# The seams around the seven-product feed-forward layers of a two-layer encoder, reordered, and the third weight sum made by an adding transfer

## Chip, core and metric

The kernel runs on one core of one Trainium2 chip. The metric is the device time of one launch in microseconds (us). The kernel is hand-scheduled: every engine (TensorE, VectorE, ScalarE, POOL and the queue SP that issues most transfers) has its own instruction list in program order, and semaphores are all that ties them together.

## What is computed

Cut to what matters, for 512 tokens of 1024 features in float32:

```python
for l in range(2):
    x = x + 0.5 * swiglu(rms_norm(x, g[0]), ffn_w_in[l, 0], ffn_w_out[l, 0])
    h = rms_norm(x, g[1])
    x = x + (s5_mixer(h, ...) if l == 0 else mla_attention(h, k_shared, v_shared, ...))
    x = x + 0.5 * swiglu(rms_norm(x, g[2]), ffn_w_in[l, 1], ffn_w_out[l, 1])
    if l == 0:
        k_shared, v_shared = shared_kv(x, ...)
return rms_norm(x, final_norm)
```

`swiglu` multiplies by a 1024 x 5632 matrix, takes silu(gate) * up over 2816 hidden features, and multiplies by a 2816 x 1024 matrix. There are four of them. The first (called FFN0A) is done plainly in two stages. The other three, FFN0B (after the S5 mixer), FFN1A (first of layer 1) and FFN1B (last), are in what the change calls the unit form.

## The kernel before

All matrices are split into a high and a low float32r part, and every product is three matmuls: low times high, high times low, high times high (`three`, lines 2388 to 2390). ScalarE makes the high part by a copy (`slots_hi`, line 1341), VectorE the low part by subtracting it from the raw weights (`slots_lo`, line 1956).

**The unit form.** A feed-forward layer has 22 hidden tiles of 128, in two parts of 11. Tile 0 is a plain pair: gate and up by ordinary products (`plain_pair`). Tiles 1 to 21 are units: the 2x2 blocks of weights [A11 A12; A21 A22] (gate/up by the two halves of the input features) and of inputs (two token halves) are multiplied with seven products in place of eight. For that, POOL makes four sums of weight blocks for each unit: `sum1` (line 1008), `sum2` (1019), `sum4` (1024) and `sum3` (1013), and VectorE makes the sums of inputs T1 to T4 once for each layer (`t_sums`, lines 1974 to 1977), from which `t_hi` (ScalarE, 1372) and `t_lo` (VectorE, 1982) make the two parts. A unit's seven products need four splits: (u, 1) is A12 and A11, (u, 2) is S1 and S2, (u, 3) is S4, (u, 4) is S3 and A22. TensorE's order in the block of unit u is 5(u), 1(u), 7(u-1), 2(u), 6(u), 4(u-1), 3(u): products 7 and 4 of a unit stand in the next unit's block, and split (u, 4) is needed last. In the last unit of a part they stand behind the third and the sixth tile of the first output product.

Between its products TensorE waits for copies that ScalarE takes of the banks: `copy_fifth` (1377), `copy_first` (1384), `copy_first_and_sixth` (1389). VectorE adds them in (`gate_sum` 1996, `up_second` 2012), scales (`gate_scale` 2006), multiplies (`gate_up` 2023) and splits the hidden tile (`unit_g_lo` 2029).

**Order.** SP waits on counters of finished products and then loads the next weights into 14 slots of 4 KB per partition (`w_slots`); the first pair has slots 10 to 13 among them. The order of splits is the list `SPLIT`, and ScalarE and VectorE follow it word for word in `first_units`, `units` and `last_unit`.

**Seams.** Before each unit-form layer there is a seam: the last tiles of the stage before (gated-unit tiles of the mixer, `glu`; output tiles and the K/V product for FFN1A; the attention's output product, `WO`, for FFN1B) update x, ScalarE scales it (`product_input`, 1364) and squares it for the norm, VectorE makes the low part (`product_lo`, 1965), the sums T and their splits. TensorE runs the plain pair as the inputs come, then the sum of squares by tokens (`sums_by_tokens`), then unit 1. The reciprocal root of the norm, `root_by_tokens` (1405) on ScalarE, is spread over partitions by TensorE (`spread`).

## Time and profile before

| | |
|---|---|
| median of 3 runs | 1779.38 us (1778.65 to 1780.81) |
| profiled execution, its own time | 1781.4 us |
| its span, first to last instruction | 1779.6 us |
| mean granted TensorE clock | 0.989 of full speed |
| TensorE busy | 1718.1 us, 97% of the span |
| VectorE, ScalarE, POOL busy | 1284.6, 809.3, 721.1 us |
| moved by DMA | 256.84 MB |

TensorE is busy for nearly the whole span, so the time is its work, plus its idle gaps, plus what is lost where it runs at less than the full clock. Engine busy times of the others say little by themselves: what counts is where TensorE waits for them.

### The profile page before, as it was taken

The numbers are of one execution on the slowest core, as the hardware profiler recorded it, in microseconds if no ns is written. First come the engines' busy times: TensorE is split into PE (matmuls) and PEld (weight loads), VectorE is DVE, ScalarE is ACT, GpSimd is POOL, SyncE is SP. The second block draws the span as 40 slices with busy tenths as digits, with TensorE's granted clock in tenths as the row PEclk, the third lists the DMA queues.
The fourth block names the chain that finished last, engine by engine and source line by source line (L and its number), as shares of the span: only waits on it lengthen the run. The fifth ranks groups of instructions, "written<-read, shape, count | busy, mean of one in ns | idle before, by whom it ended". The sixth has DMA issues, their size and how long they took to land.

```text
span 1779.6 us, 27059 instructions
## 1 busy us (share of the span) xinstructions
PE 1718.1 (97%) x10875; PEld 1508.5 (85%) x10875; DVE 1284.6 (72%) x1427; ACT 809.3 (45%) x1248; POOL 721.1 (41%) x528
## 2 busy tenths in 40 slices
PE   9999999998997999999989999999999899999998
PEld 6888887877887988998879989998877699889986
DVE  7878898648577874896679857874874788648853
ACT  6342233347345542554355523543574465325542
POOL 8997273025034652551145305731200356027501
PEclk9999999999998999999999999999999899999999
DMA  6364556698324543564335534652410245435541
GB/s 201 119 172 130 172 152 173 208 314 277 121 78 126 177 142 101 178 180 140 94 96 181 176 107 139 192 161 71 142 36 24 78 150 183 130 125 178 167 127 57
DMA packets 116268, 256.84 MB, mean 144 GB/s; under 512 B 26064, under 2 KB 36432, under 8 KB 115120
## 3 DMA queue, kind: packets, MB, share of 16 engines
q1 hardware_dynamic: 105088, 239.41, 43.3%
q0 software_dynamic: 2592, 13.51, 2.3%
q10 hardware_dynamic: 8464, 2.20, 0.5%
q8 instruction: 87, 1.43, 0.3%
q14 instruction: 37, 0.30, 0.1%
HBM read 232.01 MB, written 23.07 MB: 143 GB/s over the span
## 4 chain that ended last, share of the span: by engine, by line
PE 78%; DVE 10%; ACT 4%; DMA 4%; issue 3%; SPq 1%; POOL 0%; DVEq 0%; ACTq 0%; POOLq 0%
PE bank L2388 25%; PE bank L2389 25%; PE bank L2390 25%; DVE w_slots L1956 2%; DMA w_slots_raw<-wout 1%; DVE w_split L1717 1%; PE bank L2853 1%; DVE h_products L1965 1%; DMA w_slots_raw<-wunit 1%; PE bank L2832 1%; ACT w_slots L1341 1%; DVE g_split L1731 0%; DMA s_y<-u_and_y 0%; ACT w_split L1136 0%; DMA x_res<-xT 0%
## 5 line engine op out<-in xcount | busy, mean ns | idle before, releaser
L1956 DVE TENSOR_TENSOR w_slots<-w_slots_raw,w_slots 128x1024 fp32r<-128x1024 f32 (+1 forms) x324 | 450.9, 1423 | 169.6 <-ACT w_slots L1341 123.1
L2388 PE MATMUL bank<-h_products,w_slots 128*128 128x256 f32 (+1 forms) x1812 | 522.9, 289 | 32.9 <-DVE x_res L2315 8.4
L2389 PE MATMUL bank<-h_products,w_slots 128*128 128x256 f32 (+1 forms) x1812 | 519.7, 287 | 0.0
L2390 PE MATMUL bank<-h_products,w_slots 128*128 128x256 f32 (+1 forms) x1812 | 519.5, 287 | 0.0
L2388 PEld LDWEIGHTS bank<-h_products,w_slots 128*128 128x128 f32 x1812 | 349.1, 193 | 42.9 <-issue 14.1
L1341 ACT ACTIVATE w_slots<-w_slots_raw 128x1024 fp32r<-128x1024 f32 (+1 forms) x324 | 300.2, 966 | 158.1 <-DMA w_slots_raw<-wout 118.8
L2389 PEld LDWEIGHTS bank<-h_products,w_slots 128*128 128x128 f32 x1812 | 349.2, 193 | 2.1
L2390 PEld LDWEIGHTS bank<-h_products,w_slots 128*128 128x128 f32 x1812 | 349.1, 193 | 2.1
L1717 DVE TENSOR_TENSOR w_split<-w_raw,w_split 128x1024 fp32r<-128x1024 f32 x98 | 163.5, 1677 | 96.3 <-ACT w_split L1136 95.6
L2388 PE MATMUL bank<-g_tiles,w_slots 128*128 128x512 f32 (+1 forms) x539 | 208.2, 386 | 0.0
L2389 PE MATMUL bank<-g_tiles,w_slots 128*128 128x512 f32 (+1 forms) x539 | 207.6, 385 | 0.0
L2390 PE MATMUL bank<-g_tiles,w_slots 128*128 128x512 f32 (+1 forms) x539 | 207.3, 385 | 0.0
L1008 POOL TENSOR_TENSOR w_slots_raw<-w_slots_raw 128x512 f32<-128x512 f32 x63 | 110.4, 1752 | 203.0 <-DMA w_slots_raw<-wunit 202.7
L2388 PE MATMUL bank<-h_split,w_split 128*128 128x512 f32 x432 | 170.7, 395 | 3.5 <-DVE gate L1729 2.2
L2389 PE MATMUL bank<-h_split,w_split 128*128 128x512 f32 x432 | 168.3, 390 | 0.0
L2390 PE MATMUL bank<-h_split,w_split 128*128 128x512 f32 x432 | 168.3, 390 | 0.0
L1136 ACT ACTIVATE w_split<-w_raw 128x1024 fp32r<-128x1024 f32 x98 | 102.4, 1055 | 137.8 <-PE bank L2390 116.8
L1019 POOL TENSOR_TENSOR w_slots_raw<-w_slots_raw 128x512 f32<-128x512 f32 x63 | 87.2, 1385 | 139.4 <-DMA w_slots_raw<-wunit 122.2
L995 POOL TENSOR_TENSOR sq_sum<-sq_sum,sq 128x512 f32<-128x512 f32 x20 | 28.2, 1411 | 270.2 <-ACT sq L1155 164.1
L1013 POOL TENSOR_TENSOR w_slots_raw<-w_slots_raw 128x512 f32<-128x512 f32 x63 | 95.4, 1515 | 65.1 <-DMA w_slots_raw<-wunit 64.6
L2388 PE MATMUL bank<-g_split,w_split 128*128 128x512 f32 x304 | 118.6, 390 | 0.2 <-DVE g_split L1932 0.2
L2390 PEld LDWEIGHTS bank<-g_tiles,w_slots 128*128 128x128 f32 x539 | 101.3, 188 | 20.3
(362 smaller groups left out, 2800.4 us busy)
## 6 DMA issues: line engine op xcount, KB each, us to landing
w_slots_raw<-wunit SPq DMA_DIRECT2D x189, 512.0 KB, 3.8
w_raw<-wstream SPq DMA_DIRECT2D x98, 512.0 KB, 4.0
w_slots_raw<-wout SPq DMA_DIRECT2D x66, 512.0 KB, 4.1
w_slots_raw<-wunit SPq DMA_DIRECT2D x63, 256.0 KB, 4.3
op_slot<-s_ops SPq DMA_DIRECT2D x5, 2048.0 KB, 11.2
s_ops<-ops_out SPq DMA_DIRECT2D x16, 512.0 KB, 3.2
op_slot<-s_ops POOLq DMA_DIRECT2D x3, 2048.0 KB, 13.9
s_ops<-c_pow POOLq DMA_DIRECT2D x8, 512.0 KB, 5.3
```

The source lines that it names most:

```text
L995: nc.gpsimd.tensor_tensor(ACC[:], ACC[:], SQ[:, k % 2, :], ALU.add).then_inc(s_sum, 1)
L1008: tt(raw(u, S1), raw(u, S1), WR[:, unit_slot(u, S1), 0, :], ALU.add).then_inc(s_sums, 1)
L1013: tt(raw(u, S3), raw(u, S3), WR[:, unit_slot(u, S3), 0, :], ALU.add).then_inc(s_sum3, 1)
L1019: tt(raw(u, S2), raw(u, S1), raw(u, A11), ALU.add).then_inc(s_sums, 1)
L1136: nc.scalar.activation(W[:, r, 0, :], RAW[:, r, :], ACT.Copy).then_inc(s_hi, 1)
L1341: nc.scalar.activation(slots(False, key, 0), slots(True, key, 1), ACT.Copy).then_inc(s_whi, 1)
L1717: tt(W[:, r, 1, :], RAW[:, r, :], W[:, r, 0, :].bitcast(F32), ALU.subtract).then_inc(s_lo, 1)
L1956: tt(slots(False, key, 1), slots(True, key, 1), slots(False, key, 0).bitcast(F32), ALU.subtract).then_inc(s_wlo, 1)
L1965: stt(h8(False, s, j, 1, e, 2), X[:, k, :], col(GAINS[s] + k), h8(False, s, j, 0, e, 2).bitcast(F32), ALU.mult, ALU.subtract).then_inc(s_p ...
L2388: mm(bank, hi, x_hi, start=start, stop=True, skip_group_check=True)
L2389: mm(bank, hi, x_lo, start=False, stop=True, skip_group_check=True)
L2390: return mm(bank, lo, x_hi, start=False, stop=True, skip_group_check=True)
```

## The change

1. The third sum of each unit (63 in all) is made no more by POOL. SP loads the two blocks A11' (columns 512 to 1023) and A22 (1536 to 2047) with one 512 KB transfer where it had one of 512 KB and one of 256 KB, and POOL then issues a transfer of 256 KB that adds columns 1024 to 1535 onto the first block in place. ScalarE waits for that transfer's semaphore.
2. Slots: four more (14 to 17), placed ahead of the others, for the first pair of FFN0B and FFN1B; in FFN0B odd and even units change places. SP loads pairs and unit 1 earlier.
3. Orders: in the last unit of a part split (u, 4) comes ahead of the second output pack, and output pack 3 behind the unit. In the seams the input sums come earlier in VectorE's list (the first of the four, `t_first`, a tile earlier), POOL's adds for unit 2 wait for the last input split, and K/V runs tile by tile over both its column packs in place of pack by pack.
4. The root and its table load are moved in ScalarE's first units; `spread` moves from the end of unit 1 to behind product 1 of unit 2.

```diff
-PAIR_SLOTS = (10, 12)
+PAIR_SLOTS = ((14, 16), (10, 12), (14, 16))
...
-                SPLIT += [("out", s, part, 0), ("out", s, part, 1), ("out", s, part, 2), ("unit", s, u, 4), ("out", s, part, 3)]
+                SPLIT += [("out", s, part, 0), ("unit", s, u, 4), ("out", s, part, 1), ("out", s, part, 2)]
...
             def load_sum3(s, u):
 
-                a = unit_slot(u, S3)
-                sp.dma_start(WR[:, a, :, :], unit_weights(s, u)[:, 512:1536].rearrange("p (q n) -> p q n", q=2)
+                a = unit_slot(s, u, S3)
+                sp.dma_start(WR[:, place(a):place(a) + 2, 1, :], unit_weights(s, u).rearrange("p (q n) -> p q n", q=4)[:, 1::2, :]
                              ).then_inc(s_ld[a], 16)
-                sp.dma_start(WR[:, a + 1, 1, :], unit_weights(s, u)[:, 1536:2048]).then_inc(s_up_in[u % 2], 16)
...
             def sum3(s, u):
 
                 loaded(s, u, S3)
-                tt(raw(u, S3), raw(u, S3), WR[:, unit_slot(u, S3), 0, :], ALU.add).then_inc(s_sum3, 1)
+                pool.dma_start(raw(s, u, S3), wunit[units_before(s, u)][:, 1024:1536], accum_op=ALU.add
+                               ).then_inc(s_sum3[u % 2], 16)
...
             def first_units(s):
 
-                sum3(s, 1)
+                pool.wait_ge(s_t_lo, 4 * s + 4)
                 sum1(s, 2)
-                pool.wait_ge(s_prod, DONE["pair", s, 0])
+                if s == FFN1A:
+                    pool.wait_ge(s_prod, DONE["pair", s, 0])
                 sum2(s, 2)
                 sum4(s, 2)
+                sum3(s, 1)
...
-            for k in range(1, 7):
+            for k in range(1, 6):
                 square_sum(N_IN0B, k)
             sum1(FFN0B, 1)
+            pool.wait_ge(s_lo, KVD)
             sum2(FFN0B, 1)
+            sum4(FFN0B, 1)
+            square_sum(N_IN0B, 6)
+            square_sum(N_IN0B, 7)
             pool.wait_ge(s_used, KVD)
-            sum4(FFN0B, 1)
-            square_sum(N_IN0B, 7)
             first_units(FFN0B)
...
                 elif n == 4:
-                    act.wait_ge(s_sum3, units_before(s, u) + 1)
-                    act.wait_ge(s_up_in[u % 2], up_loaded(s, u))
+                    act.wait_ge(s_sum3[u % 2], third_loaded(s, u))
...
+            def t_first(s, j):
+
+                dve.wait_ge(s_traw, 4 * s + j + 1)
+                link(stt(h8(True, s, j, 1, T1), X[:, 2 * j, HALVES[0]], col(GAINS[s] + 2 * j), h8(True, s, j, 1, T3),
+                         ALU.mult, ALU.subtract))
...
                 gate_scale(s, u - 1)
                 slots_lo("out", s, part, 0)
                 up_second(s, u - 1)
+                slots_lo("unit", s, u, 4)
                 slots_lo("out", s, part, 1)
-                slots_lo("out", s, part, 2)
-                slots_lo("unit", s, u, 4)
                 gate_up(s, u - 1)
                 gate_sum(s, u)
                 unit_g_lo(s, u - 1)
                 gate_scale(s, u)
-                slots_lo("out", s, part, 3)
                 up_second(s, u)
+                slots_lo("out", s, part, 2)
...
             for j in range(1, HALF):
-                if j + 3 < HALF:
-                    slots_lo("out", FFN0B, 1, j + 3)
-                elif j == HALF - 2:
-                    split(KVD, -AHEAD)
-                elif j == HALF - 1:
-                    split(KVD, 1 - AHEAD)
-                    slots_lo("pair", FFN1A, 0)
                 for d in out_tiles(j):
                     add_out(FFN0B, 1, d)
                     if d >= 1:
                         kv_and_product_lo(d - 1)
+                if j + 2 < HALF:
+                    slots_lo("out", FFN0B, 1, j + 2)
+                else:
+                    split(KVD, j - 9 - AHEAD)
...
-            for k in range(5):
+            for k in range(2):
                 final(0, k)
             add_half(1)
-            for k in range(5, DT):
+            for k in range(2, DT):
                 final(0, k)
...
-            for q in range(2):
-                pack(KVD + q)
-                for k in range(DT):
-                    if q == 0:
-                        pe.wait_ge(s_h_lo, H_BASE[KVD] + k + 1)
+            for k in range(DT):
+                pe.wait_ge(s_h_lo, H_BASE[KVD] + k + 1)
+                for q in range(2):
+                    if k == 0:
+                        pack(KVD + q)
```

**Order on VectorE, seam before FFN0B**, from the last update of x (`x_res<-x_res,up`) to the last input split (`h_products<-h_products_raw,h_products`, which is `t_lo`). Before:

```order
L2118 TENSOR_TENSOR x_res<-x_res,up 128x8x64 [waits glu_gated]
L1965 SCALAR_TENSOR_TENSOR h_products<-x_res,cols,h_products 128x512 [waits product_input_hi]
L1982 TENSOR_TENSOR h_products<-h_products_raw,h_products 128x1024 [waits t_hi]
L1965 SCALAR_TENSOR_TENSOR h_products<-x_res,cols,h_products 128x512 [waits product_input_hi]
L1974 SCALAR_TENSOR_TENSOR h_products_raw<-x_res,cols,h_products_raw 128x256 [waits t_raw]
L1975 SCALAR_TENSOR_TENSOR h_products_raw<-x_res,cols,h_products_raw 128x256 [waits dve_step]
L1976 SCALAR_TENSOR_TENSOR h_products_raw<-x_res,negative_gains,h_products_raw 128x256
L1977 SCALAR_TENSOR_TENSOR h_products_raw<-x_res,negative_gains,h_products_raw 128x256 [waits dve_step]
L1956 TENSOR_TENSOR w_slots<-w_slots_raw,w_slots 128x2x512 [waits weight_sums,slot_hi] x2
L1982 TENSOR_TENSOR h_products<-h_products_raw,h_products 128x1024 [waits t_hi]
L1956 TENSOR_TENSOR w_slots<-w_slots_raw,w_slots 128x512 [waits slot_hi]
```

With the change:

```order
L2157 TENSOR_TENSOR x_res<-x_res,up 128x8x64 [waits glu_gated]
L2006 SCALAR_TENSOR_TENSOR h_products_raw<-x_res,cols,h_products_raw 128x256 [waits x_updated]
L2007 SCALAR_TENSOR_TENSOR h_products_raw<-x_res,negative_gains,h_products_raw 128x256
L2008 SCALAR_TENSOR_TENSOR h_products_raw<-x_res,negative_gains,h_products_raw 128x256 [waits dve_step]
L1983 TENSOR_TENSOR w_slots<-w_slots_raw,w_slots 128x2x512 [waits weight_sums,slot_hi]
L1992 SCALAR_TENSOR_TENSOR h_products<-x_res,cols,h_products 128x512 [waits product_input_hi]
L2013 TENSOR_TENSOR h_products<-h_products_raw,h_products 128x1024 [waits t_hi]
L1983 TENSOR_TENSOR w_slots<-w_slots_raw,w_slots 128x2x512 [waits weight_sums,slot_hi]
L1983 TENSOR_TENSOR w_slots<-w_slots_raw,w_slots 128x512 [waits slot_hi]
```

Eleven rows are nine: the earlier tile's low part and split are done before, three of the four sums stand directly behind x, and one weight split instead of two is ahead of the last `t_lo`.

**Order on ScalarE, first units of FFN0B**, from the split of unit 2's sums to the copy of the spread root (`rstd<-bank`). Before:

```order
L1341 ACTIVATE w_slots<-w_slots_raw 128x2x512 [waits weight_sums]
L1384 ACTIVATE gate_parts<-bank 128x256 [waits products_done]
L1405 ACT_TABLE_LOAD
L1405 ACTIVATE rstd_diagonal_of_inputs<-eye,attn_stat 128x128 [waits rms_reciprocal]
L1405 ACTIVATE rstd_diagonal_of_inputs<-eye,attn_stat 128x128 x3
L1415 ACT_TABLE_LOAD
L1341 ACTIVATE w_slots<-w_slots_raw 128x2x512 [waits up_weights_loaded1,third_sum_ready]
L1341 ACTIVATE w_slots<-w_slots_raw 128x512 [waits weight_sums]
L1419 ACTIVATE rstd<-bank 128x512 [waits rstd_spread]
L1394 ACTIVATE gate<-gate 128x512 [waits gate_scaled]
L1389 ACTIVATE gate_parts<-bank 128x256 [waits products_done]
```

With the change:

```order
L1364 ACTIVATE w_slots<-w_slots_raw 128x2x512 [waits weight_sums]
L1406 ACTIVATE gate_parts<-bank 128x256 [waits products_done]
L1364 ACTIVATE w_slots<-w_slots_raw 128x2x512 [waits third_sum_loaded1]
L1364 ACTIVATE w_slots<-w_slots_raw 128x512 [waits weight_sums]
L1411 ACTIVATE gate_parts<-bank 128x256 [waits products_done]
L1427 ACTIVATE rstd_diagonal_of_inputs<-eye,attn_stat 128x128 [waits rms_reciprocal]
L1427 ACTIVATE rstd_diagonal_of_inputs<-eye,attn_stat 128x128 x3
L1440 ACT_TABLE_LOAD
L1399 ACTIVATE fifth_product<-bank 128x256 [waits products_done]
L1364 ACTIVATE w_slots<-w_slots_raw 128x2x512 [waits slot_loaded7]
L1444 ACTIVATE rstd<-bank 128x512 [waits rstd_spread]
```

The root (`rstd_diagonal_of_inputs`) stood ahead of the split that waits for unit 1's third sum, and now stands behind it; the copy `gate_parts` that TensorE's product 7 needs stands ahead of the root now.

**Order on POOL, same place**, units 1 and 2 of FFN0B and the next. Before:

```order
L1013 TENSOR_TENSOR w_slots_raw<-w_slots_raw 128x512 [waits slot_loaded5]
L1008 TENSOR_TENSOR w_slots_raw<-w_slots_raw 128x512 [waits slot_loaded9]
L1019 TENSOR_TENSOR w_slots_raw<-w_slots_raw 128x512 [waits weight_sums,slot_loaded7,products_done]
L1024 TENSOR_TENSOR w_slots_raw<-w_slots_raw 128x512 [waits weight_sums]
L1008 TENSOR_TENSOR w_slots_raw<-w_slots_raw 128x512 [waits slot_loaded2]
L1019 TENSOR_TENSOR w_slots_raw<-w_slots_raw 128x512 [waits weight_sums,slot_loaded0,products_done]
L1024 TENSOR_TENSOR w_slots_raw<-w_slots_raw 128x512 [waits weight_sums,products_done]
L1013 TENSOR_TENSOR w_slots_raw<-w_slots_raw 128x512 [waits slot_loaded12]
```

With the change:

```order
L1022 TENSOR_TENSOR w_slots_raw<-w_slots_raw 128x512 [waits slot_loaded2,t_lo,pack_used]
L1034 TENSOR_TENSOR w_slots_raw<-w_slots_raw 128x512 [waits weight_sums,slot_loaded0]
L1039 TENSOR_TENSOR w_slots_raw<-w_slots_raw 128x512 [waits weight_sums]
L1027 DMA w_slots_raw<-wunit 128x512 [waits slot_loaded12]
L1022 TENSOR_TENSOR w_slots_raw<-w_slots_raw 128x512 [waits slot_loaded9]
L1034 TENSOR_TENSOR w_slots_raw<-w_slots_raw 128x512 [waits weight_sums,slot_loaded7,products_done]
L1039 TENSOR_TENSOR w_slots_raw<-w_slots_raw 128x512 [waits weight_sums,products_done]
L1027 DMA w_slots_raw<-wunit 128x512 [waits slot_loaded5]
```

The third sum (line 1013) was an addition on POOL and is a DMA now (line 1027); for unit 1 it moved from ahead of unit 2's three sums to behind them, and these wait for the last input split (`t_lo`).

## Rows read from the trace of the kernel before

**Rows 1.** waits of TensorE: us in total, times, longest us
```profile
PE bank L2388 <- DVE x_res L2315: 8.4, 1, 8.4
PE bank L2388 <- DVE h_products L1982: 7.7, 1, 7.7
PE bank L2388 <- DVE w_slots L1956: 5.5, 7, 1.5
...
PE bank L2388 <- DVE bank L2012: 4.4, 8, 1.7
PE bank L2388 <- ACT gate_parts L1389: 4.2, 3, 1.4
PE bank L2388 <- DVE kv_input L1736: 3.5, 2, 1.8
...
PE bank L2388 <- ACT fifth_product L1377: 1.9, 3, 0.6
...
PE bank L2388 <- ACT rstd L1419: 0.8, 1, 0.8
```

**Rows 2.** busy time by windows (x instructions), PEclk the granted clock
```profile
515.00:532.80 17.80, 17.80 (x80) 14.47 (x78) 14.43 (x14) 6.44 (x10) 8.69 (x6) 1.00 0.33 104
541.50:547.00 5.50, 5.50 (x26) 5.50 (x27) 3.08 (x5) 1.33 (x3) 0.00 (x0) 0.51 0.24 66
891.00:900.00 9.00, 7.22 (x20) 5.29 (x21) 7.76 (x8) 5.45 (x9) 6.06 (x5) 0.62 0.30 87
1412.60:1419.00 6.40, 6.36 (x18) 5.05 (x19) 4.28 (x6) 4.26 (x7) 1.63 (x2) 0.64 0.01 3
```

**Rows 3.** timeline of TensorE, seam before FFN0B: start, us, [idle before]
```profile
541.50 0.55 PE L2388 MATMUL bank<-h_products,w_slots 128*128 128x256 f32 x1 [7.66 <-DVE h_products L1982]
```

**Rows 4.** timeline of VectorE, last gated-unit tile to the first unit: start, us
```profile
515.24 0.47 DVE L1974 SCALAR_TENSOR_TENSOR h_products_raw<-x_res,cols,h_products_raw 128x256 f32<-128x256 f32 x1
...
523.38 1.22 DVE L2118 TENSOR_TENSOR x_res<-x_res,up 128x512 f32<-128x512 f32 x1
...
530.08 1.52 DVE L1974 SCALAR_TENSOR_TENSOR h_products_raw<-x_res,cols,h_products_raw 128x256 f32<-128x256 f32 x1
...
540.19 1.21 DVE L1982 TENSOR_TENSOR h_products<-h_products_raw,h_products 128x1024 fp32r<-128x1024 f32 x1
```

**Rows 5.** timeline of POOL in a steady unit: sum4 and the third sum
```profile
606.41 1.64 POOL L1024 TENSOR_TENSOR w_slots_raw<-w_slots_raw 128x512 f32<-128x512 f32 x1
608.02 1.27 POOL L1013 TENSOR_TENSOR w_slots_raw<-w_slots_raw 128x512 f32<-128x512 f32 x1
```

**Rows 6.** timeline of ScalarE in the first units: the root
```profile
548.69 1.28 ACT L1405 ACTIVATE rstd_diagonal_of_inputs<-eye,attn_stat 128x128 f32<-128x128 f32 x4
```

**Rows 7.** timeline of VectorE before the K/V product
```profile
878.71 1.23 DVE L1717 TENSOR_TENSOR w_split<-w_raw,w_split 128x1024 fp32r<-128x1024 f32 x1 [9.33 <-ACT w_split L1136]
```

**Rows 8.** timeline of VectorE before the last feed-forward layer
```profile
1406.04 1.49 DVE L1974 SCALAR_TENSOR_TENSOR h_products_raw<-x_res,cols,h_products_raw 128x256 f32<-128x256 f32 x1
```

**Rows 9.** the same unit on VectorE, from gate_sum to gate_sum
```profile
595.52 0.70 DVE L1996 TENSOR_TENSOR bank<-bank,gate_parts 128x512 f32<-128x512 f32 x1 [0.40 <-PE bank L2390]
...
605.60 0.70 DVE L1996 TENSOR_TENSOR bank<-bank,gate_parts 128x512 f32<-128x512 f32 x1
```

**Rows 10.** the same unit on ScalarE
```profile
609.28 2.52 ACT L1341 ACTIVATE w_slots<-w_slots_raw 128x1024 fp32r<-128x1024 f32 x3
```

**Rows 11.** DMA issues: count, KB each, us to landing
```profile
op_slot<-s_ops POOLq DMA_DIRECT2D x3, 2048.0 KB, 13.9
...
bc_in_even<-bcd POOLq DMA_DIRECT2D x4, 256.0 KB, 4.8
...
pos<-pos POOLq DMA_DIRECT2D x1, 256.0 KB, 5.5
```

**Rows 12.** timeline of VectorE, where the last unit of a part begins
```profile
635.84 0.70 DVE L1996 TENSOR_TENSOR bank<-bank,gate_parts 128x512 f32<-128x512 f32 x1 [0.65 <-PE bank L2390]
```

**Rows 13.** timeline of POOL, last unit of a part: the third sum
```profile
639.78 1.30 POOL L1013 TENSOR_TENSOR w_slots_raw<-w_slots_raw 128x512 f32<-128x512 f32 x1 [9.82 <-DMA w_slots_raw<-wunit]
```

More of the change, by code:

```diff
@@ L786, in _ @@
             load_sum1(FFN1A, 2)
+            sp.wait_ge(s_prod, DONE["pair", FFN1A, 1])
+            load_sum3(FFN1A, 2)
             second_pair_and_on(FFN1A)
+            sp.wait_ge(s_prod, DONE["out", FFN1A, 1, 3])
+            load_out(FFN1A, 1, 9)
             sp.wait_ge(s_prod, DONE["out", FFN1A, 1, 6])
@@ L1653, in _ @@
                     unit_hi(FFN1B, 1, 1)
+            unit_hi(FFN1B, 1, 2)
             act.wait_ge(s_x, X_BASE[WO] + DT)
@@ L2047, in first_units @@
                 slots_lo("unit", s, 2, 3)
+                gate_sum(s, 1)
+                slots_lo("unit", s, 3, 1)
                 gate_scale(s, 0)
+                up_second(s, 1)
+                slots_lo("unit", s, 3, 2)
                 gate_up(s, 0)
-                units(s, 2, 9)
+                slots_lo("unit", s, 3, 3)
+                unit_g_lo(s, 0)
+                slots_lo("unit", s, 2, 4)
+                gate_scale(s, 1)
+                gate_up(s, 1)
+                units(s, 3, 9)
                 last_unit(s, 0)
@@ L2216, in _ @@
                         h_lo(d - 1, G_DQ, H, H_BASE[DQ])
+                if j + 2 < HALF:
+                    slots_lo("out", FFN1A, 1, j + 2)
+                else:
+                    split(DQ, j - 9 - AHEAD)
             h_lo(DT - 2, G_DQ, H, H_BASE[DQ])
@@ L2728, in _ @@
             plain_pair(FFN0B)
-            sums_by_tokens(N_IN0B, BK[6])
+            sums_by_tokens(N_IN0B)
             pe.wait_ge(s_glu, DT)
             pe.wait_ge(s_t_lo, 4)
-            unit(FFN0B, 1, BK[6])
-            for u in range(2, 11):
+            for u in range(1, 11):
                 unit(FFN0B, u)
@@ L2893, in _ @@
             plain_pair(FFN1B)
-            sums_by_tokens(N_IN1B, BK[6])
+            sums_by_tokens(N_IN1B)
             pe.wait_ge(s_t_lo, 12)
-            unit(FFN1B, 1, BK[6])
-            for u in range(2, 11):
+            for u in range(1, 11):
                 unit(FFN1B, u)
```

303 lines of the change are left out of this document (158 added, 145 removed).

## The prediction, made before the changed kernel ran

> **What bounds the kernel now.** The page comes first: TensorE is busy for 97% of the span, so a gain can only come out of its idle time or of a lost clock. Then its waits, longest first [rows 1]. Those at the unit-form layers come to 36 us, and by their place they are of two kinds. At the three seams stand 8.4 us for x (before FFN1B), 7.7 us for the last input split (before FFN0B), 3.5 us for K/V inputs, the longest, 1.5 us, of the waits for w_slots and 0.8 us for the root's copy (before FFN1A), and in unit 2 of each layer 1.4 us for gate_parts and 0.6 us for fifth_product. The other 4.0 us for w_slots and the 4.4 us for bank stand at the six ends of a part. The windows [rows 2] show what else a gap costs. At the full clock 80 matmuls took 17.8 us, 0.22 each. Behind the first gap the granted clock was 0.51, about the lower of the two levels, for 5.5 us: 2.7 us lost. Behind the second, 20 matmuls took 7.2 us where 4.5 were due, 2.7 lost; behind the third, 18 took 6.4 for 4.0, 2.4 lost. Last come the timelines of the engines at these places and in one steady unit, where TensorE never waits.
>
> **Seam before FFN0B (cost now 7.7 + 2.7 + 2.0 = 12.4 us).** TensorE began unit 1 at 541.5 after 7.7 us idle, so it had ended the pair and the norm's sums at 533.8 [rows 3]. VectorE went without a break from x at 523.4 to the last split at 541.4 [rows 4]. The order shows that it now does three sums, one weight split, one product low part and the last split. Uncrowded, a sum is 0.47 us; with POOL adding beside it, 1.5 [rows 4]. So from x's end, 524.6: 3 x 0.5 + 1.2 + 0.8 + 1.2 gives 529.3; all crowded, 3 x 1.5 + 2.3 + 1.8 + 2.3 gives 535.5. POOL's adds for units 1 and 2 are moved off this stretch but for one square sum, so I take 530 to 531, and TensorE goes on at 533.8 without a gap, so without the low clock. A new wait stands behind it: unit 2's spread needs the root, and the root is now behind unit 1's third sum. POOL starts at the last split (530), takes three adds of 1.3 to 1.6 us like those of [rows 5], and issues at about 534.5. With a landing time L the sum is there at 534.5 + L; split, small split, copy and root (1.3 us, [rows 6]) take 3.3 more. TensorE wants it 10.1 us after 533.8, at 543.9. With L = 5.8 it waits 0 to 1 us; I take 0.7. **Term: -11.7 us** (bounds -6 if the crowd stays, -12.4).
>
> **Seam before FFN1A (now 3.5 + 1.5 + 0.8 + 2.0 + 2.7 = 10.5 us).** VectorE stood 9.3 us behind a weight split whose pack had just been loaded [rows 7], with two finished output tiles queued behind it. The change puts the tiles first, loads the packs three output packs sooner, and K/V by k needs the last tile 14 triples of 0.67 us after its start, 9.3 us, instead of 7, 4.7 us. The tile's x, scaling and low part take some 3 us, so both K/V waits go and the clock stays up. The pair then begins 10.9 us after the last output product; VectorE's queue for it (pair split 1.2, low parts, sums, pair split 1.2) is done 2 us earlier uncrowded and 1 us later crowded. Unit 2's sums wait for the first pair bank here, 1.2 us before unit 1 starts, so the third sum is issued 1.6 us into unit 1 and the root comes at 1.6 + L + 3.3 = 10.7 us against 10.1 wanted, with 0.4 us for what else is late. **Term: -9.5 us** (bounds -5, -10.5).
>
> **Seam before FFN1B (now 8.4 + 2.0 + 2.4 = 12.8 us).** VectorE reaches the seventh x late because its queue is full: it waits for ScalarE in every tile and does its sums beside POOL's three adds for unit 1, 1.49 us for one that takes 0.47 alone [rows 4, 8]. The change moves one of these sums a tile earlier, out of the crowd: 1.0 us sooner, no more. POOL's adds stay where they are. The gap stays above 7 us and the clock drops as before. Of unit 2's 2.0 us the copies' new order removes most; a wait of 0.3 us for the root is new. **Term: -2.7 us** (bounds 0, -6).
>
> **The third sum by transfer, steady units.** POOL's addition of 1.27 us [rows 5] becomes a transfer of 256 KB. What hides it: in the block of unit u, from S = 595.5 to the next at 605.6 (period 10.1, [rows 9]), POOL's sum4 ends and the third sum starts 2.4 to 2.6 us after the block's start (608.0 against 605.6, [rows 5, 9]). It lands at S + 2.6 + L. ScalarE splits it (2.52 us for three, one of half size, so 1.0, [rows 10]) and everything behind this split on ScalarE waits: the copy for gate_sum, the hidden tile's high part (behind VectorE's split and gate_up), the next weight split, then copy_fifth, which TensorE wants 4.3 us into the next block. From the split's end that chain is 1.2 + 0.7 + 0.6 + 1.0 + 0.3 = 3.8 us. So S + 2.6 + L + 1.0 + 3.8 must not pass S + 14.4: **L up to 7.0 us is free, and every microsecond above stretches each of some 51 steady units by one.** No adding transfer stands in this trace. POOL's plain ones of 256 KB landed after 4.8 and 5.5 us, its 2048 KB ones after 13.9 [rows 11]: 4.7 us for each further MB, so a second pass over 256 KB costs 1.2. The bounds are 4.8 (nothing for the add) and 6.7 us (5.5 and a second pass); I take the middle, 5.8. **Term: 0 us.** What VectorE gains where POOL no longer adds is no gain of time, since TensorE doesn't wait there.
>
> The Trainium skill's page "DMA: Bandwidth & Descriptors", section on the anatomy of one DMA, fits 2.0 us plus size over 436 GB/s to transfers from this queue; for 256 KB that is 2.6 us, an estimate by the page, 3.2 with a second pass, and by it the third sums would cost no wait anywhere and the whole sum would be some 12 us lower. The rows of this kernel's plain transfers speak against it.
>
> **Ends of a part (now 8.4 us).** The load under the last third sum landed 3.9 us into the block (639.8 against 635.8, [rows 12, 13]), so the sum is there at 3.9 + L, its low part 2.2 later, 11.9 with L = 5.8; product 7 wants it at 11.5, and product 4 then waits 0.9 more for up_second, which stands behind the same split. That is 1.35 us for each of six ends, 8.1 in all. **Term: 0 us** (6 us gained at L = 4.8, 5 lost at 6.7). **Unit 12 of each layer:** its sums wait for loads that start only as output products free slots, so POOL comes to the third sum later than in steady units. I choose 2 us for that, which no row here gives; of the 1.2 us that L = 5.8 leaves under 7.0 it takes all and 0.8 more, three times, rounded down: **+2 us**. The last edit (two final tiles instead of five ahead of the second half) leaves VectorE's list as long as before up to the second reciprocal: 0.
>
> **Sum:** -11.7 - 9.5 - 2.7 + 0 + 2 = -21.9 us. The profiled execution took 1781.4 us, 2.0 over the median of the runs, 1779.38; it would be 1759.5, the median **1757.5 us**. With L at its bounds the dozen places where it counts give 1748 and 1768.
>
> **Rivals.**
> - *The adding transfer is the bound.* If L is above 7.0 us, the copies for TensorE are late in every unit. At 7.5 us: 0.55 x 51 = 28 us, and 1.7 us more at six ends, three seams and three units 12, 20 us; against -22 this gives 1806 us. It decides from L = 7.1 on (12 x 1.15 = 14 of the 22 us are gone at 6.95, the rest at 63 us for each us). For: the upper bound 6.7 is near, weight loads run beside it, and ScalarE's list has nothing else to do meanwhile. Against: both bounds lie below. Chance 0.19. The Trainium skill's page "Collectives: The Full Stack", section on the bandwidth ceiling, says that a reduction in the DMA path needs two source reads and runs at half a copy's rate; that is the second pass of my upper bound and no more.
> - *The crowd moves, not goes.* Seam orders are tight, and one late item (a pair split, the root, the sum for tokens) holds TensorE long enough that the clock falls again. Then each of two seams keeps some 6 us: 1769 to 1776 us. Chance 0.11.
> - *No effect*, gains and new waits cancel: 1779 us. Chance 0.04.
>
> **Chances.** Forecast 0.66. Its own range is 1748 to 1768. To hold 8 in 10 the range takes in the second and third rival and the near end of the first: 1748 to 1790. A difference of 0.2%, 3.6 us, is what a measurement can tell. Faster 0.75, same 0.06, slower 0.19.
>
> **What would show it.** Right: no gap of over 2 us before FFN0B and FFN1A, granted clock 1.0 there; still 7 us and a low clock before FFN1B; third-sum transfers landing in 5 to 6.7 us; unit period 10.1 us. Wrong: a unit period above 10.2 us with TensorE waiting for gate_parts or fifth_product in each unit, or a low clock at three seams.

## The result and the profile after

The changed kernel takes 1769.55 us (median of 7 runs, 1767.49 to 1774.80). The kernel before, run beside it, took 1781.59 (7 runs, 1778.65 to 1782.67). The ratio is 0.9943, with a 95% interval of 0.9928 to 0.9957: 12 us faster by the medians and 10 by the ratio, where 22 were forecast. The profiled execution has a span of 1767.7 us, 11.9 less than before.

TensorE's waits in the changed kernel, longest first (us in total, times, longest), to be laid beside [rows 1]:

```profile
PE bank L2433 <- ACT gate_parts L1411: 8.9, 3, 3.2
PE bank L2433 <- DVE x_res L2357: 8.3, 1, 8.3
PE bank L2433 <- DVE bank L2043: 4.8, 7, 1.2
...
PE bank L2433 <- DVE w_slots L1983: 3.3, 4, 1.3
...
PE bank L2433 <- ACT sq L1610: 1.5, 1, 1.5
...
PE bank L2716 <- ACT rstd_diagonal_of_inputs L1427: 1.2, 2, 0.9
```

The 7.7 us for the last input split and the K/V waits are gone, as forecast. The 8.4 us for x before FFN1B is still there (8.3). But the waits for gate_parts have grown from 4.2 to 8.9 us, and that was not forecast. There are three as before, one at each layer, but they are not the same waits. Before, TensorE waited in unit 2's block for the copy of unit 1's sixth product (1.4 us each); those are gone, as forecast. Now it waits one unit later, in the block of unit 3, for unit 2's copy (`copy_first_and_sixth(s, 2)`), 2.7 to 3.2 us each. In unit 2's block three waits for up_second are new (bank, 1.2, 0.9 and 0.9 us). The busy time in windows shows that the clock went with them (the last three numbers are the granted clock, the DMA share and GB/s):

```profile
520.00:540.00 20.00, 20.00 (x120) 17.86 (x119) 13.44 (x14) 8.44 (x11) 13.29 (x10) 1.00 0.31 91
550.00:560.00 10.00, 7.05 (x51) 6.65 (x52) 6.78 (x9) 4.85 (x8) 4.65 (x4) 0.92 0.62 169
560.00:570.00 10.00, 10.00 (x66) 10.00 (x65) 7.37 (x11) 6.45 (x11) 1.45 (x3) 0.74 0.29 69
1390.00:1400.00 10.00, 2.47 (x11) 1.70 (x10) 8.65 (x8) 4.25 (x5) 5.46 (x4) 0.74 0.49 169
1400.00:1410.00 10.00, 9.22 (x32) 7.50 (x33) 8.59 (x12) 6.63 (x10) 2.57 (x2) 0.75 0.01 2
```

Before FFN0B TensorE is now busy throughout, at the full clock. Yet a gap of 2.7 us at 559 puts the next 10 us at a mean clock of 0.74, so the clock that the seam saved was lost 25 us later. The gap in TensorE's timeline (start, us, idle before it and what ended that):

```profile
559.22 0.58 PE L2433 MATMUL bank<-h_products,w_slots 128*128 128x256 f32 x1 [2.67 <-ACT gate_parts L1411]
```

How the gap comes about is in ScalarE's timeline of these units (start, us, idle before it and what ended that):

```profile
546.13 0.59 ACT L1444 ACTIVATE rstd<-bank 128x512 f32<-128x512 f32 x1
...
549.92 0.63 ACT L1416 ACTIVATE gate<-gate 128x512 f32<-128x512 f32 x1 [2.93 <-DVE gate L2037]
550.46 1.04 ACT L1364 ACTIVATE w_slots<-w_slots_raw 128x1024 fp32r<-128x1024 f32 x1
553.39 0.63 ACT L1421 ACTIVATE g_tiles<-gate 128x512 fp32r<-128x512 f32 x1 [1.89 <-DVE gate L2050]
...
558.26 0.63 ACT L1416 ACTIVATE gate<-gate 128x512 f32<-128x512 f32 x1 [2.77 <-DVE gate L2037]
558.80 0.36 ACT L1411 ACTIVATE gate_parts<-bank 128x256 f32<-128x256 f32 x1
```

and in VectorE's:

```profile
546.27 3.02 DVE L1983 TENSOR_TENSOR w_slots<-w_slots_raw,w_slots 128x1024 fp32r<-128x1024 f32 x1 [2.16 <-ACT w_slots L1364]
549.21 0.68 DVE L2037 TENSOR_TENSOR gate<-bank,rstd 128x512 f32<-128x512 f32 x1
549.81 0.42 DVE L2043 TENSOR_TENSOR bank<-bank,fifth_product 128x256 f32<-128x256 f32 x1
...
557.55 0.68 DVE L2037 TENSOR_TENSOR gate<-bank,rstd 128x512 f32<-128x512 f32 x1
```

There is one gate tile, and it passes from VectorE (gate_scale) to ScalarE (SiLU), back (gate_up), over (high part), back (low part), and only then may gate_scale of the next unit write it. In the changed order splits of unit 3 stand between these steps, one of them taking 3.0 us beside POOL where 1.2 is usual. ScalarE sits idle for 2.9, 1.9 and 2.8 us on this chain. The copy of unit 2, whose products had long been done, stands behind the second SiLU: it comes at 558.80, and TensorE goes on at 559.22. ScalarE does not wait there for unit 2's third sum.

The new transfers, among the DMA issues (count, KB each, median us to landing):

```profile
w_slots_raw<-wunit SPq DMA_DIRECT2D x189, 512.0 KB, 4.6
w_slots_raw<-wunit POOLq DMA_DIRECT2D x63, 256.0 KB, 4.6
...
bc_in_even<-bcd POOLq DMA_DIRECT2D x4, 256.0 KB, 4.6
bc_in_odd<-bcd POOLq DMA_DIRECT2D x4, 256.0 KB, 5.4
```

The last two lines are plain transfers of the same size and queue. By the view of their line, the adding ones land after 3.9 us at the least, 4.6 in the median and 6.8 at the most. Before, SyncE's loads of 512 KB landed after 3.8 us, now after 4.6 (one in three of them has another form now: two blocks in place of one).

### The profile page after: what moved, and what is told of

It reads as the page before. It is cut to its first block, busy times and chain, and to the rows that moved or that the text cites. A ratio compares the mean times of both kernels' runs of the same rounds, so it can differ in the third digit from the quotient of the medians.

```text
span 1767.7 us, 26942 instructions
## 1 busy us (share of the span) xinstructions
PE 1713.1 (97%) x10875; PEld 1507.0 (85%) x10875; DVE 1241.4 (70%) x1427; ACT 806.5 (46%) x1248; POOL 668.8 (38%) x528
## 3 DMA queue, kind: packets, MB, share of 16 engines
q0 software_dynamic: 11664, 30.03, 8.3%
## 4 chain that ended last, share of the span: by engine, by line
PE 76%; DVE 8%; DMA 6%; ACT 4%; issue 4%; POOL 1%; SPq 1%; DVEq 0%; ACTq 0%; POOLq 0%
PE bank L2433 24%; PE bank L2434 24%; PE bank L2435 24%; DMA w_slots_raw<-wunit 3%; DVE w_slots L1983 1%; DVE w_split L1744 1%; ACT w_slots L1364 1%; PE bank L2891 1%; DMA op_slot<-s_ops 1%; DVE h_products L1992 1%; PE bank L2870 1%; DMA s_y<-u_and_y 1%; DVE g_split L1758 0%; PE bank L2590 0%; POOL w_slots_raw L1039 0%
## 5 line engine op out<-in xcount | busy, mean ns | idle before, releaser
L1983 DVE TENSOR_TENSOR w_slots<-w_slots_raw,w_slots 128x1024 fp32r<-128x1024 f32 (+1 forms) x324 | 416.2, 1305 | 213.5 <-ACT w_slots L1364 164.3
L1364 ACT ACTIVATE w_slots<-w_slots_raw 128x1024 fp32r<-128x1024 f32 (+1 forms) x324 | 304.8, 966 | 278.4 <-DMA w_slots_raw<-wunit 177.0
L1022 POOL TENSOR_TENSOR w_slots_raw<-w_slots_raw 128x512 f32<-128x512 f32 x63 | 100.5, 1595 | 235.5 <-DMA w_slots_raw<-wunit 217.9
L1009 POOL TENSOR_TENSOR sq_sum<-sq_sum,sq 128x512 f32<-128x512 f32 x27 | 36.5, 1353 | 322.1 <-ACT sq L1178 212.2
L1034 POOL TENSOR_TENSOR w_slots_raw<-w_slots_raw 128x512 f32<-128x512 f32 x63 | 88.8, 1410 | 175.2 <-DMA w_slots_raw<-wunit 159.3
L2433 PE MATMUL bank<-g_split,w_split 128*128 128x512 f32 x304 | 118.8, 391 | 0.5 <-DVE g_split L1959 0.4
L2435 PE MATMUL bank<-g_split,w_split 128*128 128x512 f32 x304 | 118.3, 389 | 0.0
```

What stands on the lines that cost most here:

```text
L1009: nc.gpsimd.tensor_tensor(ACC[:], ACC[:], SQ[:, k % 2, :], ALU.add).then_inc(s_sum, 1)
L1022: tt(raw(s, u, S1), raw(s, u, S1), raw(s, u, S1, 0), ALU.add).then_inc(s_sums, 1)
L1034: tt(raw(s, u, S2), raw(s, u, S1), raw(s, u, A11), ALU.add).then_inc(s_sums, 1)
L1364: nc.scalar.activation(slots(False, key, 0), slots(True, key, 1), ACT.Copy).then_inc(s_whi, 1)
L1983: tt(slots(False, key, 1), slots(True, key, 1), slots(False, key, 0).bitcast(F32), ALU.subtract).then_inc(s_wlo, 1)
L2433: mm(bank, hi, x_hi, start=start, stop=True, skip_group_check=True)
```

## The experiments

All times are medians. Each group of kernels ran beside the kernel before: experiments 1 to 4 (1781.9 us), 5 to 8 (1780.5 us) and, on another chip, 9 to 11 (1783.1 us). Differences to the changed kernel or to another experiment are differences of medians; between two groups 2 to 3 us of them can be the group's, and there the ratios to the kernel before are the better guide.

**1. The third sum back on POOL.** Theory A said that the transfer is free and the rest of the missing gain lies in the order of units 2 and 3; rival B, that the landing holds them. The loads go back with it, one of 512 and one of 256 KB.

```
-  pool.dma_start(raw(s, u, S3), wunit[...][:, 1024:1536], accum_op=ALU.add).then_inc(s_sum3[u % 2], 16)
+  tt(raw(s, u, S3), raw(s, u, S3), raw(s, u, S3, 0), ALU.add).then_inc(s_sum3, 1)
```

> The changed kernel with the third sum back as an addition on POOL (its quarters loaded as before); all other orders and slots as changed. Theory A (the transfer takes work from POOL and costs TensorE nothing; what the change did not gain comes from the order of units 2 and 3): 3 to 8 us slower than the changed kernel, 1773 to 1778, of it 3.4 us at the six ends of a part, where TensorE's waits go back from 5.0 to 8.4 us; the waits of 2.7 to 3.2 us for gate_parts in the block of unit 3 stay. Rival B (the transfer's landing is what holds units 2 and 3): those waits go, and the kernel is 5 us or more faster than the changed one.

Measured: 1762.70 us (1761.58 to 1764.44), 0.9895 of before (0.9883 to 0.9908): 7 us faster than the changed kernel. Neither expectation held. The transfer does cost time, and not by holding unit 2's copy, for that wait became longer (TensorE's waits):

```profile
PE bank L2434 <- ACT gate_parts L1412: 12.4, 3, 4.2
PE bank L2434 <- DVE x_res L2358: 8.3, 1, 8.3
...
PE bank L2434 <- DVE bank L2044: 1.2, 2, 0.8
```

What went are all waits for w_slots and bank at the six ends of a part (5.0 us), those for up_second in unit 2 (2.9) and those for the root (1.2). What came are 3.5 us more for gate_parts and 2.0 us inside the second parts. All waits together fell from 48.3 to 44.4 us, 3.9 of the 5.1 us by which the profiled span is shorter; the rest is not traced. So the changed kernel has no wait at its ends but what the transfer makes. ScalarE's waits tell the same. In the changed kernel:

```profile
ACT w_slots L1364 <- DMA w_slots_raw<-wunit: 177.0, 59, 6.5
```

With the sum on POOL, what ended its idle time before the same line:

```profile
  DMA w_slots_raw<-wunit: 13.0, 6
  POOL w_slots_raw L1028: 10.3, 12
```

**2. The copy ahead, alone.**

```
   unit_hi(s, 3, 3)
+  copy_first_and_sixth(s, 2)
   unit_hi(s, 2, 4)
   silu(s, 1)
-  copy_first_and_sixth(s, 2)
```

> The changed kernel with one move: on ScalarE the copy of unit 2's first and sixth product stands ahead of the split of its third sum and of the SiLU of unit 1, which waits for VectorE's gate. Theory A: the copy is then early, but the copy of unit 3's fifth product still stands behind that SiLU, so the wait only changes its name from gate_parts to fifth_product: gain of 0 to 2 us, 1768 to 1770. Rival C (the copy's place alone is the fault): the three waits of 2.7 to 3.2 us go with the lost clock behind them, 9 to 13 us, 1757 to 1760.

Measured: 1773.87 us (1766.86 to 1777.60), 0.9954 of before (0.9938 to 0.9970): no gain. As theory A had it, the wait for gate_parts is gone and two others stand in its place, at each of the three seams (TensorE, first seam):

```profile
559.11 0.36 PE L2433 MATMUL bank<-h_products,w_slots 128*128 128x256 f32 x1 [1.51 <-DVE w_slots L1983]
...
562.88 0.39 PE L2433 MATMUL bank<-h_products,w_slots 128*128 128x256 f32 x1 [2.10 <-ACT fifth_product L1399]
```

The copy's place alone is not the fault; rival C falls.

**3. The early gate.** The first units' lists on both engines.

```
 ScalarE                                   VectorE
-  unit_hi(s, 3, 1)                       -  slots_lo("unit", s, 3, 1)
   act.wait_ge(s_spread, s + 1); RSTD        gate_scale(s, 0)
+  unit_hi(s, 3, 1)                          up_second(s, 1)
   copy_first(s, 2)                       +  slots_lo("unit", s, 3, 1)
   silu(s, 0)                             -  slots_lo("unit", s, 3, 2)
   unit_hi(s, 3, 2)                          gate_up(s, 0)
+  unit_hi(s, 3, 3)                       +  slots_lo("unit", s, 3, 2)
   unit_g_hi(s, 0)                        -  slots_lo("unit", s, 3, 3)
-  unit_hi(s, 3, 3)                          unit_g_lo(s, 0)
+  copy_first_and_sixth(s, 2)             -  slots_lo("unit", s, 2, 4)
   unit_hi(s, 2, 4)                          gate_scale(s, 1)
   silu(s, 1)                             +  slots_lo("unit", s, 3, 3)
-  copy_first_and_sixth(s, 2)             +  slots_lo("unit", s, 2, 4)
   unit_g_hi(s, 1)                           gate_up(s, 1)
```

> The changed kernel with the first units' lists reordered on ScalarE and VectorE: the root's copy, gate_scale of unit 0 and up_second of unit 1 ahead of the first split of unit 3; the splits of unit 3 in ScalarE's idle time ahead of the high part of unit 0; gate_scale of unit 1 ahead of two splits; the copy of unit 2 ahead of its SiLU wait. Theory A (the chain of the single gate tile, 2.6 to 3.3 us of idle ScalarE twice at each seam, is the limit): the waits for up_second (2.9 us in three), gate_parts (8.9 in three) and fifth_product (0.6) go, with 4 us of low clock behind them: 12 us faster than the changed kernel, 1757. Rival B (the transfer of unit 2's third sum, issued 5.3 us into its block, comes late): the wait for gate_parts stays above 1.5 us each and the gain is under 5 us.

Measured: 1757.73 us (1756.29 to 1758.42), 0.9868 of before (0.9854 to 0.9882): 11.8 us faster than the changed kernel, where 12 were expected. Every one of the three waits for gate_parts is gone, and so are those for up_second in unit 2. At two of the seams 1.3 us of smaller waits stand one unit later. Most of what is left for w_slots (5.8 of 7.0 us) stands at the ends of the parts (TensorE's waits):

```profile
PE bank L2433 <- DVE x_res L2357: 8.3, 1, 8.3
PE bank L2433 <- DVE w_slots L1983: 7.0, 8, 1.4
...
PE bank L2433 <- DVE bank L2043: 2.8, 6, 0.5
...
PE bank L2433 <- ACT fifth_product L1399: 1.4, 2, 0.7
```

**4. The seam before FFN1B filled.**

```
 ScalarE, tile d                           VectorE, tile d
+  t_hi(FFN1B, d // 2 - 1)  (d odd)          add_wo(d - 1)
   act.wait_ge(s_x, X_BASE[WO] + d)       -  product_lo(FFN1B, d - 1)
-  square(N_IN1B, d - 1)                     (d even) t_sums(FFN1B, d // 2 - 1)
   product_input(FFN1B, d - 1)            +  (d odd)  t_lo(FFN1B, d // 2 - 1)
+  square(N_IN1B, d - 1)                  +  product_lo(FFN1B, d - 1)
-  t_hi(FFN1B, d // 2 - 1)  (d odd)          (d odd)  t_first(FFN1B, d // 2)
                                          -  (d odd)  t_lo(FFN1B, d // 2 - 1)
```

> The changed kernel with the seam before FFN1B alone reordered: ScalarE makes the product's input ahead of the square, and VectorE does the sums or the low part of the tile before in the 1.3 us in which it waits for that input. Theory A (VectorE's queue is full there, with 1.3 us idle in each of seven tiles, and that sets x): the wait of 8.3 us for x_res falls to 0 to 2 us and the clock stays up: 8 to 11 us faster than the changed kernel, 1759 to 1762. Rival D (the pair's weights or the crowd with POOL's three adds set it): the wait stays above 5 us, gain under 4 us.

Measured: 1767.47 us (1759.11 to 1774.10), 0.9917 of before (0.9897 to 0.9938); against the changed kernel 2 us, less than the spread of the runs. By itself inconclusive. The wait did fall:

```profile
1397.26 0.50 PE L2435 MATMUL bank<-h_products,w_slots 128*128 128x512 f32 x1 [2.50 <-DVE x_res L2357]
```

The wait for the root behind it grew from 0.3 to 1.1 us, and from the wait at the start of the attention stage's latent (1260.07 in the changed kernel, 1262.38 here) to that for gate_parts behind this seam (1440.78 and 1437.74) the kernel needs 5.4 us less. Elsewhere this execution had waits that the changed kernel's had not: 2.2 us in unit 7 of FFN0B, 1.9 at the end of a part. Experiment 6 tries the same edit where such waits are gone.

**5 and 6. Early gate and POOL; all three.** No new edits: 5 joins 1 and 3, 6 adds 4.

> The early-gate order of the first units together with the third sum back on POOL. Theory A2 (the seams' orders gain, the adding transfer costs, wherever it is used): at the ends of a part the waits of 7.9 us that the early-gate kernel has go to under 1, and the 2.5 us behind w_slots and fifth_product inside two parts go as well: 7 to 10 us faster than the early-gate kernel, 1748 to 1751. Rival E (the long waits of the seams come back when POOL adds beside VectorE there): gate_parts or w_slots waits of over 1.5 us in the blocks of unit 3, and 1755 us or more.

> The same with the seam before FFN1B filled as well. If the gains add up: the wait for x_res 8.3 to 2.5 us, root 1 us late, clock up in the 20 us behind: 5 to 8 us faster than the kernel without the filled seam, 1741 to 1745.

Measured: 5 takes 1746.17 us (1744.96 to 1748.04), 0.9805 of before (0.9793 to 0.9818), 11.6 us faster than the early gate alone and better than expected; no wait at a part's end, and rival E's waits stay at 0.8. So in these orders the transfer cost more than in experiment 1. 6 takes 1740.91 us (1740.61 to 1742.52), 0.9777 (0.9765 to 0.9790), 5.3 us faster than 5: the filled seam is worth that. It beats both kernels, the one before by 40 us in medians. TensorE's waits in 6:

```profile
PE bank L2436 <- DVE w_slots L1984: 2.7, 4, 1.4
PE bank L2436 <- DVE x_res L2358: 2.5, 1, 2.5
PE bank L2436 <- ACT fifth_product L1400: 2.2, 3, 0.7
...
PE bank L2436 <- DVE bank L2044: 1.2, 3, 0.7
```

and two of the windows that were slow in the changed kernel:

```profile
560.00:570.00 10.00, 10.00 (x86) 10.00 (x85) 8.94 (x12) 6.55 (x12) 5.55 (x4) 1.00 0.64 184
...
1400.00:1410.00 10.00, 10.00 (x86) 10.00 (x85) 9.58 (x10) 6.49 (x11) 5.65 (x4) 1.00 0.36 108
```

**7. The kernel before with the transfer alone** (the edit of 1 in the other direction).

> The kernel before with the adding transfer alone; its orders and slots as they were. Theory A2 (the transfer is a cost): part ends wait more than the 8.4 us of before, 12 to 18, and some units inside a part wait 1 to 2 us: 4 to 12 us slower than before, 1785 to 1793. Rival F (the transfer relieves POOL and VectorE at the seams, and costs only beside the new orders): 2 to 6 us faster than before, 1776 to 1779.

Measured: 1792.29 us (1787.25 to 1803.40), 1.0069 of before (1.0045 to 1.0092), 11.8 us slower. So the change consists of a gain of some 19 us by its orders and slots (experiment 1 against before) and a loss by the transfer, 7 us in the new orders, 12 in the old and 12 in those of the early gate (3 against 5). TensorE's waits for w_slots have grown from 5.5 us in 7 to

```profile
PE bank L2387 <- DVE w_slots L1955: 13.3, 7, 3.0
```

with 3.0, 2.4, 1.8, 1.6, 1.3 and 2.0 us at the six ends.

**8. The crowd back.** POOL's list before FFN0B as in the kernel before: square sum 6, then the three sums of unit 1 with no wait for the stage's last split but the one ahead of the third, and no wait for the low parts ahead of unit 2.

```
-  pool.wait_ge(s_lo, KVD)
   sum2(FFN0B, 1)
+  pool.wait_ge(s_used, KVD)
   sum4(FFN0B, 1)
...
-  pool.wait_ge(s_t_lo, 4 * s + 4)    (FFN0B alone)
```

> The changed kernel with POOL's list at the seam before FFN0B as before: the second and third sum of unit 1 beside VectorE's last tile, no wait for the splits or low parts ahead of unit 2's sum. Theory A (POOL's adds beside VectorE's sums make one 1.5 us that takes 0.5 alone): VectorE's last tile ends 2 to 4 us later and 2 to 4 us of idle TensorE stand before FFN0B; 1772 to 1775. Rival G (VectorE's list alone made the gap, not POOL's place): gap under 0.5 us and no measurable difference, 1768 to 1771.

Measured: 1771.19 us (1767.08 to 1776.69), 0.9946 of before (0.9931 to 0.9961): no difference that can be told from the changed kernel. There is no gap before unit 1. The crowd is there only in part: POOL's three sums of unit 1 are done at 523.4, before x's last update ends at 524.6, since their loads and the square sum ahead of them come earlier in this kernel than before, and VectorE's sums behind x take 0.5 us each. What falls on VectorE is a square sum and the sums of unit 2, and its splits end 1.8 us later, for which nobody waits (VectorE, the last input split and the weight splits behind it):

```profile
528.80 2.32 DVE L2013 TENSOR_TENSOR h_products<-h_products_raw,h_products 128x1024 fp32r<-128x1024 f32 x1
531.04 4.00 DVE L1983 TENSOR_TENSOR w_slots<-w_slots_raw,w_slots 128x1024 fp32r<-128x1024 f32 x2
```

against 1.21 and 2.90 us in the changed kernel. Rival G's forecast holds: with the rest of the change in place, POOL's order at this seam is worth nothing. That VectorE's shorter list alone removed the gap is not shown, for the earlier loads and squares, which keep unit 1's sums off it, were not taken back.

**9. The transfer inside the parts only**, in the kernel of 6.

```
+  if u in (10, 21):
+      tt(raw(s, u, S3), raw(s, u, S3), raw(s, u, S3, 0), ALU.add).then_inc(s_sum3_pool, 1)
+      return
   pool.dma_start(raw(s, u, S3), ..., accum_op=ALU.add).then_inc(s_sum3[u % 2], 16)
```

> The all-three kernel (early gate, seam filled, third sum on POOL) with the adding transfer put back for all units but the last one of each part. Prediction's step (a landing of up to 7.0 us after its issue is hidden in a steady unit): no wait inside the parts, 1741 to 1742. Theory A2 (the transfer can't be issued before the load under it has landed, and both land late in some units): waits of 0.5 to 1.5 us for w_slots and 0.7 for fifth_product in 2 to 6 units, above all in units 3 and 4, and 2 to 6 us slower than the all-three kernel, 1743 to 1747.

Measured: 1743.02 us (1741.76 to 1744.99), 0.9778 of before (0.9760 to 0.9796), where 6 has 0.9777 (spans 1740.4 and 1740.7 us): no difference. In units TensorE does not wait at all, so my step held there; in 6, with POOL's additions, it waited 5.9 us in units. The transfer's cost is at the seams: the root is made behind unit 1's third sum, and TensorE waits for it 4.2 us in three, where 6 has no such wait, and loses 1.3 us of clock behind the first. So used inside the parts only, the transfer gains about what it costs. ScalarE, first seam, the split of that sum and the root:

```profile
543.38 1.58 ACT L1372 ACTIVATE w_slots<-w_slots_raw 128x1024 fp32r<-128x1024 f32 x2 [5.90 <-DMA w_slots_raw<-wunit]
...
545.12 1.27 ACT L1438 ACTIVATE rstd_diagonal_of_inputs<-eye,attn_stat 128x128 f32<-128x128 f32 x4
```

POOL had issued this transfer at 536.70; it landed some 6.7 us later.

**10. The ends as before**, in the kernel of 6: the first three output packs ahead of the last unit's third split instead of one.

```
-  SPLIT += [("out", s, part, 0), ("unit", s, u, 4), ("out", s, part, 1), ("out", s, part, 2)]
+  SPLIT += [("out", s, part, 0), ("out", s, part, 1), ("out", s, part, 2), ("unit", s, u, 4)]
```

> The all-three kernel with the order of the weight splits at the ends of a part as in the kernel before: the first three output packs ahead of the split of the last unit's third sum, on ScalarE and VectorE. Theory H (this move in the change, one pack ahead of that split instead of three, is what removes the 8.4 us at the six ends; the transfer then gives 5 of them back): six waits of 0.6 to 1.3 us for w_slots and 0.4 for bank come back, 7 to 9 us slower, 1748 to 1750. Rival I (the ends' waits came from the loads' order or from a POOL late with its third sum): under 2 us slower, 1741 to 1743.

Measured: 1746.08 us (1745.37 to 1746.57), 0.9795 of before (0.9778 to 0.9811), slower than 6 by 5.2 us of medians, but by 3.2 us of the ratios, whose intervals overlap, and by 3.5 us of the spans. Six waits for w_slots came back, 1.0, 0.4, 0.5, 0.6, 0.4 and 0.4 us, 3.4 in all, and none for bank. So this move is a part of what emptied the ends: the waits came back, as theory H had it, at about half its price. That the rest is the fourth output pack, which stood ahead of up_second before, fits the missing waits for bank, but was not tried.

**11. A dead transfer**, in the kernel of 6: POOL adds, and then issues a useless copy of the same size.

```
+  if units_before(s, u) >= 10:
+      pool.dma_start(dead_dram[units_before(s, u)], wunit[...][:, 1024:1536]).then_inc(s_pos, 16)
```

> The all-three kernel, sums on POOL, with a useless plain transfer of 256 KB, memory to memory, issued by POOL behind each third sum from unit 11 of FFN0B on (53 of 63 units). If what the adding transfer costs is its traffic and the 0.87 us of its issue on POOL: SyncE's 512 KB loads slow from 3.8 to 4.5 us or more, and 3 to 6 us slower, 1744 to 1747. If it is the landing that something waits for: loads may slow, but TensorE doesn't wait, under 1.5 us slower, 1741 to 1742.5.

Measured: 1743.57 us (1739.03 to 1745.17), 0.9776 of before (0.9756 to 0.9797), where 6 has 0.9777: no difference that can be told. The traffic does slow the loads (the first line is SyncE's):

```profile
w_slots_raw<-wunit SPq DMA_DIRECT2D x189, 512.0 KB, 4.2
...
dead<-wunit POOLq DMA_DIRECT2D x53, 256.0 KB, 3.9
```

3.8 us became 4.2, and TensorE's waits rose by 0.4 us only, from 30.7 to 31.1. So much traffic alone costs next to nothing. But the dead copy is a lighter load than the adding transfer: it writes to DRAM and not into SBUF, POOL issues it in 0.52 us and not 0.87, and it has 80 packets and not 144. What the adding transfer's own traffic costs stays open.

## Why the prediction was right or wrong

The sign, and two of the mechanisms, were right; the size was 10 us off by the medians (12 by the ratio), and the profile shows where. Waits of TensorE plus lost clock (busy time times one minus the granted clock, over windows of 10 us in both kernels):

| term | forecast | before | after | came out |
|---|---|---|---|---|
| before FFN0B and its units 2, 3 | -11.7 | 9.9 + 3.5 | 3.8 + 3.2 | -6.4 |
| before FFN1A, the same | -9.5 | 8.0 + 2.5 | 5.1 + 1.3 | -4.1 |
| before FFN1B, the same | -2.7 | 10.6 + 3.3 | 13.1 + 3.0 | +2.2 |
| six ends of a part | 0 | 7.9 | 5.0 | -2.9 |
| steady units | 0 | 0 | 0 | 0 |
| unit 12 of each layer | +2 | 0.5 | 0 | -0.5 |
| latent squares after FFN1A (not in the forecast) | 0 | 0 | 1.5 | +1.5 |

These make -10.2 of the span's -11.9; 1.3 more is clock that the first execution lost at 400 to 420 us, in a stage that the change leaves alone. The 2 us for unit 12, which no row gave, did not come: TensorE waited less there than before. And of the 4.4 us for bank that the forecast puts at the six ends, 0.5 stood in unit 12.

**The gaps ahead of the layers: right.** The 7.7 us before FFN0B and the K/V and pair waits before FFN1A went (0.2 us is left), and the one before FFN1B stayed at 8.3 with its low clock. The reason given for that one, a full VectorE queue that waits for ScalarE in every tile, is borne out by experiment 4, which fills these waits and brings it to 2.5 us. One part of the reason for the first seam is not borne out: I let POOL's moved adds count there, and experiment 8, which moves them back, finds no gap.

**The step that failed: "Of unit 2's 2.0 us the copies' new order removes most"**, and the same assumption in the other two seams, where I took all 2.0 us of unit 2's waits for gained. The waits that it names did go, but I priced only the root's lateness behind them and stopped there. Behind the root the gate tile goes back and forth between two engines that work in order, and the change put splits between its steps and the copy for TensorE behind the second round. Instead of 6 us going, the waits in units 2 and 3 rose from 6.1 to 12.4 us and took the clock with them. Experiment 2 shows that no single late copy is to blame, and experiment 3 brings the chain forward and removes nearly all of it: 11.8 us, about the size of the error. Experiment 3 moves the chain's steps, the splits and the copy together; which move counts most was not tried. This is my rival that the crowd moves and does not go, to which I gave 0.11; its forecast of 1769 to 1776 us holds the result. Its mechanism is only in part the one I described: the late item was one chain, not the crowd.

**The adding transfer: right in steady units, wrong around them.** L was 4.6 us in the median, below my lower bound of 4.8, and no pass for the add shows. That steady units hide it is seen in the changed kernel and in experiment 9; in experiments 2, 4 and 8 one or two units inside a part did wait, 1.5 to 2.2 us each. But I took one L for all places, and it is longer where it counts. From the issue to the start of ScalarE's split it was 4.9, 6.8 and 5.5 us at the first units of the three layers. At the six ends it was 5.5, 6.0, 4.5, 5.6, 4.7 and 4.4 us; TensorE's waits for that sum's low part there were 0.5, 1.3, 0, 1.3, 0 and 0. My limit for an end was L = 5.4 (11.5 less 3.9 and 2.2), and each end falls on the side that it gives. The first of them, on ScalarE, with the transfer issued at 633.81:

```profile
639.31 1.06 ACT L1364 ACTIVATE w_slots<-w_slots_raw 128x1024 fp32r<-128x1024 f32 x1 [5.68 <-DMA w_slots_raw<-wunit]
```

I charged 0.7, 0.6 and 0.3 us for the root, and TensorE waited 0, 0.9 and 0.3 for it: right in the sum. What I did not charge are 2.9 us for up_second. Experiment 1 puts the transfer's whole price at 7 us: 5.0 at the ends, 2.9 for up_second and 1.2 for the root, with part of it given back by shorter waits elsewhere. The rival "adding transfer is the bound" decides from L = 7.1 in every unit, and no such stretch was seen.

The Trainium skill's page "DMA: Bandwidth & Descriptors", section on the anatomy of one DMA, gave 2.6 us for such a transfer by its fit, an estimate; the shortest of the 63 took 3.9. The Trainium skill's page "Collectives: The Full Stack", section on the bandwidth ceiling, has a reduction run at half a copy's rate because it needs a second read (its figures are for 16 MB); here 4.6 us for the adding transfer of 256 KB stand beside 4.6 and 5.4 for plain ones from the same queue, so at this size no such factor shows. In both the measurement decides.

**The ends of a part.** The term came out at -2.9 because it is two terms of opposite sign: the change's orders take the 7.9 us away, and the transfer gives 5.0 back. I had both in one sum, 8.1 us to come with L = 5.8 at every end; at three ends L was below the limit. Experiment 1 separates the two; of the 7.9, the reordered splits tried in experiment 10 are worth 3.4 in waits.

## What to carry to other kernels

A wait that is removed at a seam is only gained if nothing behind it is sized to the old gap: follow each engine's list for two more units and ask which tile is single and passes between engines most often. Put the steps of such a chain first in both lists, and fill the idle time between them with work that is due later. An addition that is moved from POOL to the DMA trades 1.3 us on that engine, less 0.9 for the issue, for 4 to 7 us of latency, and can pay only where its consumer is further off than that; here it was not at the first and last units of the loops. Look up the latency at these places, and not its median.
